# Conformer LayerNorm issued between the groups of the branch-A merge, and per-layer parameter vectors in two buffers

## The chip, the cores and the metric

The kernel runs on all 8 cores of one Trainium2 chip. Each core computes one of the 8 sequences of the batch from the first layer to the last, with no exchange between cores. The metric is the device time of the slowest core, in microseconds (us). A core has five engines with a queue each: PE (TensorE, matrix multiplication), DVE (VectorE), ACT (ScalarE), POOL (GpSimd, which here only issues the weight transfers) and SP (SyncE, which issues the other transfers).

## What is computed

The reference is a trunk of four layers over x of 2048 positions by 1024 channels (per sequence). Each layer has four token mixers A to D, merged by sigmoid gates, then a squared-ReLU MLP and a gated per-layer embedding. The change concerns mixer A, the conformer branch, and its merge:

```python
def mixer_block(h, w_in, ...):
    proj = h @ w_in
    a_in, pool_in, sc_in, g_in, gate_in = jnp.split(proj, SPLITS, axis=-1)
    a, a_gate = jnp.split(a_in, 2, axis=-1)
    ya = causal_depthwise_conv(a * jax.nn.sigmoid(a_gate), conf_dw) + conf_dw_b   # 31 taps, 512 channels
    ya = jax.nn.silu(layer_norm(ya, conf_ln_g, conf_ln_b))
    ...                                                        # yb, yc, yd
    z = jnp.einsum('bskw,kwd->bskd', branches, w_branch)       # 512 -> 1024 for each branch
    gates = jax.nn.sigmoid(gate_in.reshape(B, S, N_BRANCH, D_MODEL))
    merged = jnp.sum(gates * z, axis=2)
    return merged @ w_out

for i in range(DEPTH):                                         # DEPTH = 4
    x = x + mixer_block(rms_norm(x, norm_mix[i]), ...)
    x = x + jnp.square(jax.nn.relu(rms_norm(x, norm_mlp[i]) @ w_up[i])) @ w_down[i]
    x = x + (p[i] @ w_ple[i]) * jax.nn.sigmoid(rms_norm(x, norm_ple[i]) @ w_ple_gate[i])
return rms_norm(x, norm_final)
```

## The kernel before

Channels lie on the 128 partitions and positions on the free axis; positions are cut into 4 tiles (`tt`) of 512. The residual `xT`, its normalised copy `hT` and the merged sum `M_sb` stay on the chip for the whole run. `M_sb` serves two purposes: as `ya32` it holds mixer A's convolution output in float32 (4 channel blocks `c`), and as `Mb` the merged sum in bfloat16 (8 channel blocks `j`) over the same bytes. Weights come in slabs of 512 KB (float32 in memory) through a ring of `NSLOT` = 5 slots, in the order in which the program asks for them; the slot of a slab is refilled when the last matmul that reads it is done.

The program is written as a list of operations (`P.op`) with the data that each reads and writes. There is no scheduler: every engine executes its operations in the order in which the Python code calls `P.op`, and a semaphore wait is put before an operation whose data another engine makes. So the order of the calls is the order on each engine.

A layer runs these steps one after the other: parameters, RMS norm, `branch_A`, `merge(l, 0)`, `branch_B`, `merge(l, 1)`, and so on to `out_proj`, `ffn` and `ple`. In `branch_A` the projections come first (L270, L271). Then the convolution: channel block 0 on DVE as 31 taps over all 2048 positions (L289, L292), blocks 1 to 3 on PE as products with diagonal matrices (L316). Then the LayerNorm in two functions for each tile:

- `S1(tt)`: ACT copies and squares the 4 blocks to bfloat16 (L340, L342, 8 operations), and PE sums them over the channels by products with a matrix of ones into two PSUM banks (L344, L346, 8 matmuls).
- `S23(tt)`: ACT takes the mean out of the first bank (L351), DVE the variance (L353, L355), ACT the square root (L358), DVE the reciprocal (L360), then for each block DVE subtracts and multiplies (L363, L365) and ACT applies Silu and writes the result to `G_sb` (L367).

The calls stand as `S1(0) S1(1) S23(0) S1(2) S23(1) S1(3) S23(2) S23(3)`, and behind them `merge(l, 0)`. A merge has 32 groups, one for each tile and channel block: 8 matmuls for the gate from `hT`, 4 for the branch from `G_sb`, both by the helper line L189; ACT takes the sigmoid of the gate into one of two `TF` buffers (L392), and DVE multiplies it with the branch product into `Mb` (L395, in merge 0). Slab pairs are the outer loop, tiles the inner one. PSUM has 8 banks, handed out in turn by `next_bank`; a group takes two, so a merge can have four groups under way. Square root, Silu and Sigmoid each need another table on ACT, loaded by an operation of its own (ACT_TABLE_LOAD); copying and squaring need none.

Of the kernel before, what the change touches and what calls it, by code (L numbers as in the profile page):

```python
# [6 lines left out]
F32 = mybir.dt.float32  # L7
# [5 lines left out]
S = 2048  # L13
# [8 lines left out]
NSLOT = 5  # L22
# [60 lines left out]
def build_program(n_layers, first_layer=0, do_final=True, dbg_steps=None):  # L83
# [26 lines left out]
    Mb = Mraw[:].bitcast(BF16).rearrange("p (a b) -> p a b", b=S)  # L110
    ya32 = Mraw[:].rearrange("p (a b) -> p a b", b=S)
# [3 lines left out]
    D3 = sb("diag3_sb", [128, 2, 3, 128], BF16)  # L115
    Traw = sb("T_sb", [128, 4128], F32)
# [5 lines left out]
    vecs = sb("vecs_sb", [128, DEPTH * NV], F32)  # L122
# [18 lines left out]
    def next_bank():  # L141
        b = state["bank"]
        state["bank"] = (b + 1) % 8
        return b
# [20 lines left out]
    def Mkeys_b(j, tt):  # L165
        return [("M", j * 4 + tt)]

    def Mkeys_f(c, tt):
        return [("M", c * 8 + tt * 2), ("M", c * 8 + tt * 2 + 1)]

    def vcol(l, c):
        return vecs[:, l * NV + c:l * NV + c + 1]
# [23 lines left out]
    def load_consts():  # L196
        P.op("sp", lambda e: e.dma_start(out=vecs[:], in_=vecs_d[:, :]), writes=[("vecs",)], dma="vecs")
# [26 lines left out]
    def norm_tt(l, gcol, tt, final=False):  # L224
        if True:
# [12 lines left out]
            for j in range(NJ):  # L238
                if final:
# [3 lines left out]
                        reads=[("x", j, tt), ("TF", tf), ("vecs",)], writes=[("x", j, tt)])  # L243
                else:
# [3 lines left out]
                        reads=[("x", j, tt), ("TF", tf), ("vecs",)], writes=[("h", j, tt)])  # L248
# [8 lines left out]
    def branch_A(l):  # L257
# [6 lines left out]
        for cp in range(2):  # L264
# [14 lines left out]
            if cp == 0:  # L279
# [5 lines left out]
                def mk_tap(k):  # L285
                    wk = vcol(l, V_CW + k)
                    src = G[:, 0, GP - 30 + k:GP - 30 + k + S]
                    if k == 0:
                        return lambda: P.op("dve", lambda e: e.tensor_scalar(  # L289
                            out=ya32[:, 0, :], in0=src, scalar1=wk, scalar2=vcol(l, V_CB + 0), op0=ALU.mult, op1=ALU.add),  # L290
                            reads=g_rd + [("vecs",)], writes=y_wr)
                    return lambda: P.op("dve", lambda e: e.scalar_tensor_tensor(  # L292
                        out=ya32[:, 0, :], in0=src, scalar=wk, in1=ya32[:, 0, :], op0=ALU.mult, op1=ALU.add),
                        reads=g_rd + [("vecs",)] + y_wr, writes=y_wr)
                for k in range(31):
                    dve_taps.append(mk_tap(k))
        for c in range(1, 4):
            banks = [next_bank() for _ in range(TT)]
            for grp in range(4):
# [23 lines left out]
            for tt in range(TT):  # L323
                P.op("act", lambda e, c=c, tt=tt, b=banks[tt]: e.activation(
                    out=ya32[:, c, ts(tt)], in_=ps[b][:], func=AF.Identity, bias=vcol(l, V_CB + c)),
                    reads=[("ps", banks[tt]), ("vecs",)], writes=Mkeys_f(c, tt))
# [3 lines left out]
        def S1(tt):  # L330
            buf = tt % 2
            b1 = next_bank()
            b2 = next_bank()
            lnb[tt] = (b1, b2)
            for c in range(4):
# [13 lines left out]
        def S23(tt):  # L349
# [11 lines left out]
            for c in range(4):  # L361
                tf = next_tf()
                P.op("dve", lambda e, tf=tf, c=c, tt=tt: e.tensor_tensor(out=TF[:, tf, :], in0=ya32[:, c, ts(tt)], in1=LNM[:], op=ALU.subtract),  # L363
# [5 lines left out]
                     reads=[("TF", tf), ("vecs",)], writes=[("G", c, tt)])  # L369

        S1(0)
        S1(1)
        S23(0)
        S1(2)
        S23(1)
        S1(3)
        S23(2)
        S23(3)

    def merge(l, k):  # L380
        for jp in range(NJ // 2):
# [3 lines left out]
            for tt, j in [(tt, j) for tt in range(TT) for j in (2 * jp, 2 * jp + 1)]:  # L385
                bgt = next_bank()
# [7 lines left out]
                if k == 0:  # L394
                    P.op("dve", lambda e, tf=tf, b=bz, j=j, tt=tt: e.tensor_tensor(out=Mb[:, j, ts(tt)], in0=ps[b][:], in1=TF[:, tf, :], op=ALU.mult),  # L395
# [271 lines left out]
    if do_final:  # L667
        rmsnorm(0, V_NF, final=True)
# [130 lines left out]
```

How the kernel before makes its waits and increments, by code:

```python
    def emit(eng_name, e):  # L698
        waited = {}
        for o in P.ops[eng_name]:
            for d in o.deps:
                sem, val = d.sig
                key = id(sem)
                if waited.get(key, 0) < val:
                    e.wait_ge(sem, val)
                    waited[key] = val
            if o.fn is None:
                continue
            ins = o.fn(e)
            if o.sig is not None:
                if o.dma is not None:
                    ins.then_inc(o.sig[0], 16)
                else:
                    ins.then_inc(o.sig[0], 1)
```

## Time and profile before

| what | value |
|---|---|
| runs before, median (lowest to highest) | 5787.01 us of 3 (5764.67 to 6144.93) |
| the profiled execution: its own time | 5764.61 us |
| its span on the slowest core (core 5) | 5763.0 us |
| spans of the 8 cores | 5756.8 to 5763.0 us |
| mean granted TensorE clock of the cores | 0.951 to 0.953 |
| PE busy | 5302.4 us, 92% of the span |
| DVE busy | 2916.6 us, 51% |
| ACT busy | 1424.1 us, 25% |
| chain that ended last, by engine | PE 86%, DVE 6%, ACT 5%, issue 2%, DMA 1% |

The profiled execution is almost the fastest of the runs shown; 1.6 us of it lie outside the span. PE sets the pace of most of the time. The share of busy time is a mean over stages with different limits. The trace gives times within the span, and line numbers are those of the kernel before unless the text says "after".

### The profile page before, as it was taken

The numbers are of one execution on the slowest core, as the hardware profiler recorded it, in microseconds if no ns is written. First come the engines' busy times: TensorE is split into PE (matmuls) and PEld (weight loads), VectorE is DVE, ScalarE is ACT, GpSimd is POOL, SyncE is SP. The second block draws the span as 40 slices with busy tenths as digits, with TensorE's granted clock in tenths as the row PEclk, the third lists the DMA queues.
The fourth block names the chain that finished last, engine by engine and source line by source line (L and its number), as shares of the span: only waits on it lengthen the run. The fifth ranks groups of instructions, "written<-read, shape, count | busy, mean of one in ns | idle before, by whom it ended". The sixth has DMA issues, their size and how long they took to land.

```text
span 5763.0 us, 73035 instructions; the slowest of 8 cores (5756.8 to 5763.0 us)
## 1 busy us (share of the span) xinstructions
PE 5302.4 (92%) x24292; PEld 2381.2 (41%) x24292; DVE 2916.6 (51%) x3965; ACT 1424.1 (25%) x2337; POOL 287.7 (5%) x342
## 2 busy tenths in 40 slices
PE   6699999999869999999896999999989699999996
PEld 2244544444324454444332445444434244544442
DVE  5624555346752365534684336544477433664446
ACT  2322112122232212221324221221131422122123
POOL 0000000000000000000000000000000000000000
PEclk9899999999879999999997999999989799999997
DMA  5022333331202332323210232323221123222331
GB/s 98 1 30 34 41 32 37 37 42 27 33 4 30 37 37 28 44 37 45 27 24 11 30 37 36 37 35 40 37 35 15 15 30 38 33 37 37 40 40 64
DMA packets 323564, 198.10 MB, mean 34 GB/s; under 512 B 6144, under 2 KB 318464, under 8 KB 321152
## 3 DMA queue, kind: packets, MB, share of 16 engines
q0 software_dynamic: 320032, 175.20, 25.1%
q1 hardware_dynamic: 3168, 18.23, 1.0%
q8 instruction: 206, 3.38, 0.2%
q14 instruction: 158, 1.29, 0.1%
HBM read 360.19 MB, written 8.39 MB: 64 GB/s over the span
## 4 chain that ended last, share of the span: by engine, by line
PE 86%; DVE 6%; ACT 5%; issue 2%; DMA 1%; DVEq 0%; ACTq 0%; SPq 0%
PE ps L189 78%; PE ps L316 6%; ACT TB_sb L229 2%; PE ps L231 2%; DVE LNR_sb L360 1%; DVE TF_sb L236 1%; DVE hT_sb L245 1%; ACT T_sb L342 1%; DMA xT_sb<-xT 1%; DVE TF_sb L363 1%; ACT T_sb L340 1%; DVE T_sb L536 0%; DVE small_sb L528 0%; DVE TF_sb L365 0%; ACT L367 0%
## 5 line engine op out<-in xcount | busy, mean ns | idle before, releaser
L189 PE MATMUL ps<-hT_sb,ring_sb 128*128 128x512 bf16 x12800 | 2942.3, 383 | 105.4 <-ACT TF_sb L392 47.5
L189 PEld LDWEIGHTS ps<-hT_sb,ring_sb 128*128 128x128 bf16 x12800 | 1258.8, 99 | 1637.6 <-issue 171.8
L189 PE MATMUL ps<-M_sb,ring_sb 128*128 128x512 bf16 x5120 | 1123.3, 382 | 0.0
L189 PEld LDWEIGHTS ps<-M_sb,ring_sb 128*128 128x128 bf16 x5120 | 504.3, 99 | 611.2 <-issue 17.2
L591 ACT ACTIVATE TF_sb<-ps 128x512 f32<-128x512 f32 x512 | 306.1, 598 | 1247.0 <-PE ps L189 1219.7
L593 DVE TENSOR_TENSOR M_sb<-ps,TF_sb 128x512 bf16<-128x512 f32 x512 | 353.1, 692 | 507.5 <-ACT TF_sb L591 507.5
L618 DVE TENSOR_TENSOR xT_sb<-ps,xT_sb 128x512 f32<-128x512 f32 x512 | 349.9, 691 | 455.8 <-PE ps L189 455.7
L392 ACT ACTIVATE TF_sb<-ps 128x512 f32<-128x512 f32 x512 | 305.8, 598 | 977.5 <-PE ps L189 970.2
L189 PE MATMUL ps<-G_sb,ring_sb 128*128 128x512 bf16 x2048 | 530.0, 381 | 0.0
L398 DVE TENSOR_TENSOR TF_sb<-ps,TF_sb 128x512 f32<-128x512 f32 x384 | 265.6, 692 | 497.8 <-PE ps L189 484.7
L229 ACT ACTIVATE TB_sb<-xT_sb 128x512 bf16<-128x512 f32 x416 | 240.7, 623 | 477.7 <-PE ps L231 425.8
L316 PE MATMUL ps<-G_sb,diag_sb 128*128 128x512 bf16 x1488 | 329.3, 384 | 17.8 <-DVE diag_sb L304 17.8
L231 PE MATMUL ps<-TB_sb,ones_sb 128*128 128x512 bf16 x416 | 192.7, 492 | 128.5 <-ACT TB_sb L229 118.1
L189 PEld LDWEIGHTS ps<-G_sb,ring_sb 128*128 128x128 bf16 x2048 | 201.9, 99 | 246.5 <-issue 8.5
L400 DVE TENSOR_TENSOR M_sb<-M_sb,TF_sb 128x512 bf16<-128x512 bf16 x384 | 266.1, 693 | 40.9 <-DVE TF_sb L398 1.4
L292 DVE SCALAR_TENSOR_TENSOR M_sb<-G_sb,vecs_sb,M_sb 128x2048 f32<-128x2048 bf16 x120 | 281.6, 2347 | 4.9 <-DVE M_sb L292 0.5
L245 DVE SCALAR_TENSOR_TENSOR hT_sb<-xT_sb,vecs_sb,TF_sb 128x512 bf16<-128x512 f32 x384 | 258.7, 746 | 5.4 <-DVE TF_sb L236 0.5
L236 DVE RECIPROCAL TF_sb<-TF_sb 128x512 f32<-128x512 f32 x52 | 174.2, 3349 | 137.7 <-ACT TF_sb L234 137.7
L180 POOL DMA_DIRECT2D ring_sb<-w_in x128 | 112.5, 885 | 2427.3 <-PE ps L189 2426.8
L316 PEld LDWEIGHTS ps<-G_sb,diag_sb 128*128 128x128 bf16 x1488 | 145.5, 98 | 201.6 <-issue 28.7
L395 DVE TENSOR_TENSOR M_sb<-ps,TF_sb 128x512 bf16<-128x512 f32 x128 | 87.8, 691 | 227.1 <-PE ps L189 213.8
L231 PEld LDWEIGHTS ps<-TB_sb,ones_sb 128*128 128x128 bf16 x416 | 41.8, 100 | 275.9 <-issue 270.2
(100 smaller groups left out, 2378.1 us busy)
## 6 DMA issues: line engine op xcount, KB each, us to landing
ring_sb<-w_in POOLq DMA_DIRECT2D x128, 512.0 KB, 9.3
ring_sb<-w_up POOLq DMA_DIRECT2D x64, 512.0 KB, 5.9
ring_sb<-w_down POOLq DMA_DIRECT2D x64, 512.0 KB, 5.9
ring_sb<-w_branch POOLq DMA_DIRECT2D x32, 512.0 KB, 6.3
xT_sb<-xT SPq DMA_DIRECT2D x8, 1024.0 KB, 21.7
ring_sb<-w_out POOLq DMA_DIRECT2D x16, 512.0 KB, 7.3
ring_sb<-w_ple_gate POOLq DMA_DIRECT2D x16, 512.0 KB, 7.6
outT<-xT_sb SPq DMA_DIRECT2D x8, 1024.0 KB, 12.1
```

The source lines that it names most:

```text
L189: ins = e.matmul(out_ap, lhsT=l, rhs=r, start=(i == 0), stop=(i == n - 1))
L229: P.op("act", lambda e, j=j, tt=tt, tb=tb: e.activation(out=TB[:, tb, :], in_=xT[:, j, ts(tt)], func=AF.Square), reads=[("x", j, tt)], wri ...
L231: P.op("pe", lambda e, j=j, tb=tb, bank=bank: e.matmul(ps[bank][:], lhsT=ones[:], rhs=TB[:, tb, :], start=(j == 0), stop=(j == NJ - 1)), r ...
L245: P.op("dve", lambda e, j=j, tt=tt, tf=tf: e.scalar_tensor_tensor(out=hT[:, j, ts(tt)], in0=xT[:, j, ts(tt)], scalar=vcol(l, gcol + j), in ...
L292: return lambda: P.op("dve", lambda e: e.scalar_tensor_tensor(out=ya32[:, 0, :], in0=src, scalar=wk, in1=ya32[:, 0, :], op0=ALU.mult, op1= ...
L316: ins = e.matmul(ps[banks[tt]][:], lhsT=DG[:, half, i, :], rhs=G[:, c, c0:c0 + TW], start=(k == 0), stop=(k == 30))
L392: P.op("act", lambda e, tf=tf, b=bgt: e.activation(out=TF[:, tf, :], in_=ps[b][:], func=AF.Sigmoid), reads=[("ps", bgt)], writes=[("TF", tf)])
L398: P.op("dve", lambda e, tf=tf, b=bz: e.tensor_tensor(out=TF[:, tf, :], in0=ps[b][:], in1=TF[:, tf, :], op=ALU.mult), reads=[("ps", bz), (" ...
L400: P.op("dve", lambda e, tf=tf, j=j, tt=tt: e.tensor_tensor(out=Mb[:, j, ts(tt)], in0=Mb[:, j, ts(tt)], in1=TF[:, tf, :], op=ALU.add), read ...
L591: P.op("act", lambda e, tf=tf, bank=bank: e.activation(out=TF[:, tf, :], in_=ps[bank][:], func=AF.Relu), reads=[("ps", bank)], writes=[("T ...
L593: P.op("dve", lambda e, tf=tf, bank=bank, oc=oc, tt=tt: e.tensor_tensor(out=Mb[:, oc, ts(tt)], in0=ps[bank][:], in1=TF[:, tf, :], op=ALU.m ...
L618: P.op("dve", lambda e, bank=bank, j=j, tt=tt: e.tensor_tensor(out=xT[:, j, ts(tt)], in0=ps[bank][:], in1=xT[:, j, ts(tt)], op=ALU.add), r ...
```

## The change

The edit has five parts.

1. The LayerNorm calls leave `branch_A`, which now returns the two functions `S1` and `S23`. A new function `merge0` takes the place of `merge(l, 0)`. It asks for all six slabs of the merge first, calls `S1(0)`, `S23(0)`, `S1(1)`, and then goes through the 32 groups with tiles as the outer loop. Behind the fourth group of tile `tt` it calls `S23(tt + 1)` and `S1(tt + 2)`, as far as there are such tiles. The body of a merge group is the same as before.
2. While `merge0` runs, banks 6 and 7 belong to `S1`, and the merge groups take turns over banks 0 to 5.
3. `M_sb` is laid out by tile first, so that the bfloat16 blocks of a tile cover the float32 blocks of the same tile only. DVE's 31 taps now write 4 pieces of 512 in place of one of 2048.
4. The ring gets a sixth slot. Space for it comes from the parameter vectors, of which two layers are kept in place of four, and from the second buffer of the short convolution's diagonals (`D3`).
5. The vectors of a layer are loaded by a transfer of their own, issued by SP ahead of the previous layer's `out_proj`; those of the first layer are issued behind the loads of x, where they stood ahead of them.

```diff
-NSLOT = 5
+NSLOT = 6
...
-    Mb = Mraw[:].bitcast(BF16).rearrange("p (a b) -> p a b", b=S)
-    ya32 = Mraw[:].rearrange("p (a b) -> p a b", b=S)
+    Mb = Mraw[:].bitcast(BF16).rearrange("p (t j b) -> p j t b", t=TT, j=NJ, b=TW)
+    ya32 = Mraw[:].rearrange("p (t c b) -> p c t b", t=TT, c=4, b=TW)
...
-    D3 = sb("diag3_sb", [128, 2, 3, 128], BF16)
+    D3 = sb("diag3_sb", [128, 1, 3, 128], BF16)
...
-    vecs = sb("vecs_sb", [128, DEPTH * NV], F32)
+    vecs = sb("vecs_sb", [128, 2, NV], F32)
...
     def next_bank():
-        b = state["bank"]
-        state["bank"] = (b + 1) % 8
+        nb = state.get("nb", 8)
+        b = state["bank"] % nb
+        state["bank"] = (b + 1) % nb
         return b
...
+    def load_vecs(l):
+        P.op("sp", lambda e: e.dma_start(out=vecs[:, l % 2, :], in_=vecs_d[:, l * NV:(l + 1) * NV]),
+             writes=[("vecs", l % 2)], dma="vecs%d" % (l % 2))
...
                     return lambda: P.op("dve", lambda e: e.scalar_tensor_tensor(
-                        out=ya32[:, 0, :], in0=src, scalar=wk, in1=ya32[:, 0, :], op0=ALU.mult, op1=ALU.add),
-                        reads=g_rd + [("vecs",)] + y_wr, writes=y_wr)
+                        out=ya32[:, 0, :, :], in0=src, scalar=wk, in1=ya32[:, 0, :, :], op0=ALU.mult, op1=ALU.add),
+                        reads=g_rd + [("vecs", l % 2)] + y_wr, writes=y_wr)
...
         def S1(tt):
             buf = tt % 2
-            b1 = next_bank()
-            b2 = next_bank()
+            b1, b2 = 6, 7
             lnb[tt] = (b1, b2)
...
+        return S1, S23
+
+    def merge0(l, S1, S23):
+        k = 0
+        slabs = {}
+        for key in ("g0", "b0", "g1", "g2", "b1", "g3"):
+            i = int(key[1])
+            if key[0] == "g":
+                slabs[key] = slab_in(l, 4096 + k * 1024 + i * 256)
+            else:
+                slabs[key] = load_slab(w_br_d[l, k, :, i * 512:i * 512 + 512].rearrange("(kc p) j -> p kc j", p=128), 512)
+        state["nb"] = 6
         S1(0)
+        S23(0)
         S1(1)
-        S23(0)
-        S1(2)
-        S23(1)
-        S1(3)
-        S23(2)
-        S23(3)
+        for tt in range(TT):
+            for j in range(NJ):
+                sg, vg = slabs["g%d" % (j // 2)]
+                sbr, vb = slabs["b%d" % (j // 4)]
+                merge_group(l, k, j, tt, sg, vg, sbr, vb)
+                if j == 3:
+                    if tt + 1 < TT:
+                        S23(tt + 1)
+                    if tt + 2 < TT:
+                        S1(tt + 2)
+        state["nb"] = 8
```

How this moves operations is seen on two engines. In the listings below each row is a run of like operations, with the line, the operation, and what it writes and reads; `ps` is a PSUM bank, `T_sb` what `S1` hands to PE.

ACT before, from the last operation of `S1(3)` to the merge: the LayerNorm of tiles 2 and 3, then all 32 sigmoids (L392).

```order
L342 ACTIVATE T_sb<-M_sb 128x512
L351 ACTIVATE LNM_sb<-ps 128x512
L358 ACTIVATE LNR_sb<-LNR_sb,eps_sb 128x512
L367 ACTIVATE G_sb<-TF_sb,vecs_sb 128x512 x4
...
L392 ACTIVATE TF_sb<-ps 128x512 x32
```

ACT after, from the end of `S1(1)` to the sigmoids behind `S1(2)` (L418 is the sigmoid, L354 the mean, L361 the square root, L370 the Silu, L343 and L345 copy and square, four times each).

```order
L345 ACTIVATE T_sb<-M_sb 128x512
L418 ACTIVATE TF_sb<-ps 128x512 x4
L354 ACTIVATE LNM_sb<-ps 128x512
L361 ACTIVATE LNR_sb<-LNR_sb,eps_sb 128x512
L370 ACTIVATE G_sb<-TF_sb,vecs_sb 128x512 x4
L343 ACTIVATE T_sb<-M_sb 128x512
...
L418 ACTIVATE TF_sb<-ps 128x512 x8
```

The sigmoids of four groups now stand ahead of the LayerNorm of tile 1, and the copies and squares of tile 2 stand behind that LayerNorm and ahead of the next sigmoids; before, no sigmoid stood between any of them.

PE before, from the last matmuls of `S1(3)` into the merge (the bank numbers are shown here: eight banks in turn).

```order
L344 MATMUL ps7<-T_sb,ones_sb 128x512
L346 MATMUL ps0<-T_sb,ones_sb 128x512
L189 MATMUL ps1<-hT_sb,ring_sb 128x512 x8
L189 MATMUL ps2<-G_sb,ring_sb 128x512 x4
```

PE after, at the fourth group of tile 0 and what follows it (L347 and L349 are the sums of `S1(2)`, four times each).

```order
L194 MATMUL ps1<-hT_sb,ring_sb 128x512 x8
L194 MATMUL ps2<-G_sb,ring_sb 128x512 x4
L347 MATMUL ps6<-T_sb,ones_sb 128x512
L349 MATMUL ps7<-T_sb,ones_sb 128x512
...
L194 MATMUL ps3<-hT_sb,ring_sb 128x512 x8
L194 MATMUL ps4<-G_sb,ring_sb 128x512 x4
```

The eight sums of tile 2 now stand in PE's queue between the fourth and the fifth group of tile 0; before, all 32 sums of a layer stood ahead of the first group.

## Rows read from the trace of the kernel before

**Rows 1.** The page's chain that ended last: share of the span by line.

```profile
PE ps L189 78%; PE ps L316 6%; ACT TB_sb L229 2%; PE ps L231 2%; DVE LNR_sb L360 1%; DVE TF_sb L236 1%; DVE hT_sb L245 1%; ACT T_sb L342 1%; DMA xT_sb<-xT 1%; DVE TF_sb L363 1%; ACT T_sb L340 1%; DVE T_sb L536 0%; DVE small_sb L528 0%; DVE TF_sb L365 0%; ACT L367 0%
```

**Rows 2.** The chain in order of time: start us, length us, what (layers 0 and 1).

```profile
125.05 82.23 PE ps L316 x372
...
1543.99 82.39 PE ps L316 x372
...
1706.91 405.08 PE ps L189 x1932
```

**Rows 3.** Layer 0 by stretch: PE, PEld, DVE, ACT, POOL busy; PEclk; DMA.

```profile
217.00:232.00 15.00, 0.00 (x0) 0.00 (x0) 9.90 (x11) 6.94 (x9) 0.00 (x0) 0.61 0.00 0
232.00:255.40 23.40, 8.10 (x16) 1.76 (x17) 9.95 (x11) 15.13 (x25) 0.00 (x0) 0.50 0.00 1
255.40:270.80 15.40, 9.24 (x37) 3.75 (x35) 9.95 (x11) 7.04 (x9) 0.00 (x0) 0.83 0.00 1
270.80:288.00 17.20, 4.94 (x13) 1.70 (x14) 10.09 (x12) 8.65 (x10) 0.00 (x0) 0.60 0.00 0
```

**Rows 4.** ACT in order of time, layer 0: start us, us, operation, count.

```profile
207.96 0.62 ACT L340 ACTIVATE T_sb<-M_sb 128x512 bf16<-128x512 f32 x1
...
216.28 0.58 ACT L351 ACTIVATE LNM_sb<-ps 128x512 f32<-128x512 f32 x1
...
231.41 0.61 ACT L340 ACTIVATE T_sb<-M_sb 128x512 bf16<-128x512 f32 x1
...
250.77 0.61 ACT L340 ACTIVATE T_sb<-M_sb 128x512 bf16<-128x512 f32 x1
...
285.79 1.28 ACT L392 ACT_TABLE_LOAD   x1
```

**Rows 5.** PE in order of time, layer 0, same columns.

```profile
211.84 0.59 PE L344 MATMUL ps<-T_sb,ones_sb 128*128 128x512 bf16 x1
...
255.17 0.59 PE L346 MATMUL ps<-T_sb,ones_sb 128*128 128x512 bf16 x1
255.55 3.05 PE L189 MATMUL ps<-hT_sb,ring_sb 128*128 128x512 bf16 x8
...
259.30 1.89 PE L189 MATMUL ps<-hT_sb,ring_sb 128*128 128x512 bf16 x8
...
287.83 3.57 PE L189 MATMUL ps<-hT_sb,ring_sb 128*128 128x512 bf16 x8 [12.22 <-ACT TF_sb L392]
291.19 1.44 PE L189 MATMUL ps<-G_sb,ring_sb 128*128 128x512 bf16 x4
292.47 1.89 PE L189 MATMUL ps<-hT_sb,ring_sb 128*128 128x512 bf16 x8
...
362.40 7.07 PE L189 MATMUL ps<-hT_sb,ring_sb 128*128 128x512 bf16 x32
```

**Rows 6.** PE in order of time, layer 1, at the same place.

```profile
1674.54 1.89 PE L189 MATMUL ps<-hT_sb,ring_sb 128*128 128x512 bf16 x8
...
1677.13 1.89 PE L189 MATMUL ps<-hT_sb,ring_sb 128*128 128x512 bf16 x8
```

**Rows 7.** All of PE's waits, longest first: us in total, times, longest.

```profile
PE ps L344 <- ACT T_sb L340: 128.1, 12, 15.6
...
PE ps L189 <- issue: 1.6, 4, 0.4
```

**Rows 8.** Groups by line and shape: busy us, mean ns, idle before.

```profile
L292 DVE SCALAR_TENSOR_TENSOR M_sb<-G_sb,vecs_sb,M_sb 128x2048 f32<-128x2048 bf16 x120 | 281.6, 2347 | 4.9 <-DVE M_sb L292 0.5
...
L245 DVE SCALAR_TENSOR_TENSOR hT_sb<-xT_sb,vecs_sb,TF_sb 128x512 bf16<-128x512 f32 x384 | 258.7, 746 | 5.4 <-DVE TF_sb L236 0.5
...
L553 DVE SCALAR_TENSOR_TENSOR TF_sb<-ps,vecs_sb,cst_sb 128x512 f32<-128x512 f32 x64 | 47.8, 747 | 11.7 <-PE ps L189 11.6
...
L289 DVE TENSOR_SCALAR M_sb<-G_sb,vecs_sb 128x2048 f32<-128x2048 bf16 x4 | 5.3, 1337 | 0.0
```

**Rows 9.** ACT's sigmoid by line and shape, same columns.

```profile
L392 ACT ACTIVATE TF_sb<-ps 128x512 f32<-128x512 f32 x512 | 305.8, 598 | 977.5 <-PE ps L189 970.2 <-DVE M_sb L400 5.1 <-DVE M_sb L395 2.1
```

**Rows 10.** DMA from 321 to 340 us: two slabs issued together, median us to landing.

```profile
ring_sb<-w_in POOLq DMA_DIRECT2D x2, 512.0 KB, 8.7
```

More of the change, by code:

```diff
@@ L324, in branch_A @@
                 P.op("act", lambda e, c=c, tt=tt, b=banks[tt]: e.activation(
-                    out=ya32[:, c, ts(tt)], in_=ps[b][:], func=AF.Identity, bias=vcol(l, V_CB + c)),
-                    reads=[("ps", banks[tt]), ("vecs",)], writes=Mkeys_f(c, tt))
+                    out=ya32[:, c, tt, :], in_=ps[b][:], func=AF.Identity, bias=vcol(l, V_CB + c)),
+                    reads=[("ps", banks[tt]), ("vecs", l % 2)], writes=Mkeys_f(c, tt))
         emit_taps(31)
@@ L399, in merge @@
                          reads=[("ps", bz), ("TF", tf)], writes=[("TF", tf)])
-                    P.op("dve", lambda e, tf=tf, j=j, tt=tt: e.tensor_tensor(out=Mb[:, j, ts(tt)], in0=Mb[:, j, ts(tt)], in1=TF[:, tf, :], op=ALU.add),
+                    P.op("dve", lambda e, tf=tf, j=j, tt=tt: e.tensor_tensor(out=Mb[:, j, tt, :], in0=Mb[:, j, tt, :], in1=TF[:, tf, :], op=ALU.add),
                          reads=[("TF", tf)] + Mkeys_b(j, tt), writes=Mkeys_b(j, tt))
@@ L424, in load_layer_params @@
                 op0=ALU.mult, op1=ALU.add),
-                reads=[("ps", bank), ("cst",), ("vecs",)], writes=[("cst",)])
+                reads=[("ps", bank), ("cst",), ("vecs", l % 2)], writes=[("cst",)])
     def branch_B(l):
@@ L477, in branch_B @@
                                                                        scale=vcol(l, V_PS + g)),
-                     reads=[("ps", bank), ("vecs",)], writes=[("G", g, tt)])
+                     reads=[("ps", bank), ("vecs", l % 2)], writes=[("G", g, tt)])
     def branch_C(l):
@@ L508, in branch_C @@
                 b4 = next_bank()
-                pairs = [(D3[:, db, k, :], prod[:, 8 + tt * TW - 2 + k:8 + tt * TW - 2 + k + TW]) for k in range(3)]
-                rd = [("D3", db)] + Tkeys(po + 16 + tt * 1024 - 4, 1024 + 4)
+                pairs = [(D3[:, 0, k, :], prod[:, 8 + tt * TW - 2 + k:8 + tt * TW - 2 + k + TW]) for k in range(3)]
+                rd = [("D3", 0)] + Tkeys(po + 16 + tt * 1024 - 4, 1024 + 4)
                 mm_group(ps[b3][:], pairs, rd, b3)
@@ L571, in out_proj @@
                 bank = next_bank()
-                pairs = [(v[:, kc, (j % 2) * 128:(j % 2) * 128 + 128], Mb[:, kc, ts(tt)]) for kc in range(NJ)]
+                pairs = [(v[:, kc, (j % 2) * 128:(j % 2) * 128 + 128], Mb[:, kc, tt, :]) for kc in range(NJ)]
                 rd = [("ring", s)]
@@ L592, in ffn @@
                          reads=[("ps", bank)], writes=[("TF", tf)])
-                    P.op("dve", lambda e, tf=tf, bank=bank, oc=oc, tt=tt: e.tensor_tensor(out=Mb[:, oc, ts(tt)], in0=ps[bank][:], in1=TF[:, tf, :], op=ALU.mult),
+                    P.op("dve", lambda e, tf=tf, bank=bank, oc=oc, tt=tt: e.tensor_tensor(out=Mb[:, oc, tt, :], in0=ps[bank][:], in1=TF[:, tf, :], op=ALU.mult),
                          reads=[("ps", bank), ("TF", tf)], writes=Mkeys_b(oc, tt))
@@ L612, in ffn @@
                     bank = next_bank()
-                    pairs = [(v[:, kc, (j % 2) * 128:(j % 2) * 128 + 128], Mb[:, kc, ts(tt)]) for kc in range(NJ)]
+                    pairs = [(v[:, kc, (j % 2) * 128:(j % 2) * 128 + 128], Mb[:, kc, tt, :]) for kc in range(NJ)]
                     rd = [("ring", s)]
```

54 lines of the change are left out of this document (30 added, 24 removed).

## The prediction

> **What bounds the kernel now.** I read the chain that ended last first: 78% of the span is PE in its matmul helper and 6% PE in the convolution, so time is won only where PE stands still [rows 1]. The chain in order of time shows where. In layer 0 the convolution ends at 125.05 + 82.23 = 207.28 and the unbroken run of matmuls begins at 287.83; in layer 1 the two are 1626.38 and 1706.91, so each layer has the same 80.5 us hole [rows 2, 5]. The table by stretch says that PE is not busy for most of it, and that the granted clock falls to 0.50 to 0.61 there, about half rate, 1.2 GHz [rows 3]. Of the LayerNorm, PE's own part is small; its largest single wait in the whole program is for S1's copies on ACT, 12 waits, 128.1 us [rows 7].
>
> A clean measure for the change is the stretch from 207.96, ACT's first S1 operation, to 362.40, where branch B's projections begin [rows 4, 5]. It holds the LayerNorm and 32 merge groups. A group at full rate costs 2.59 us: the 27 groups from 292.47 to 362.40 take 69.93 [rows 5]. So 83 us of the 154 are merge matmuls and some 70 are exposed. That is the prize: 4 x 70 = 280 us, 4.9%.
>
> The LayerNorm is a chain over two engines in strict program order. From ACT's mean of tile 0 (216.28) to the first S1 operation that stands behind its Silus (231.41) it takes 15.13 us; one tile with its S1 takes 250.77 - 231.41 = 19.36 [rows 4]. Neither engine is full there (DVE 9.95 of 23.4 us) [rows 3]: it is latency, not work.
>
> **The change, part by part.** The question is what PE does while that chain runs. In the new order, S1(tt + 2)'s eight sums stand on PE between groups 4 and 5 of tile tt. Their data come from ACT operations that stand behind the Silus of S23(tt + 1). So PE can't begin group 5 before the chain of tile tt + 1 is through, though group 5 needs nothing from it. I walk through layer 0 with the durations of before.
>
> Start. S1(0)'s last sum into the mean's bank starts at 211.84 and takes 0.59, so the mean can start at about 212.5 [rows 5]. 15.13 later, 227.6, ACT reaches S1(1). From S1's first operation to the first merge matmul behind its sums it was 255.55 - 250.77 = 4.78 [rows 4, 5], so the merge begins at 232.4.
>
> First group of a burst. In layer 0 the clock was still low and the group took 259.30 - 255.55 = 3.75; in layer 1 at the same place it took 1677.13 - 1674.54 = 2.59 [rows 5, 6]. I take the middle, 3.17, and keep both ends. Four groups: 3.17 + 3 x 2.59 = 10.9, to 243.3.
>
> Stall. The fourth gate product ends 0.86 (4 of a group's 12 matmuls) before the group; its sigmoid takes 0.60 [rows 9]; then 15.13 of chain, then 4.78. With 0.3 as an estimate for DVE's product of that group, which now stands ahead of the variance, PE stalls 0.60 + 15.13 + 4.78 + 0.3 - 0.86 = 20.0, to 263.3. Eight groups, 3.17 + 7 x 2.59 = 21.3, to 284.6; the same stall, to 304.6; eight groups, to 325.9. S23(3) has no S1 behind it, so PE runs on until it is out of banks: six banks are three groups, 7.8, to 333.7. The next group needs a bank that the sigmoid behind S23(3) frees. The mean starts at 325.9 - 0.86 + 0.60 = 325.6, ACT comes to that sigmoid's table load at 341.1 (15.13 + 0.3), and PE restarted 287.83 - 285.79 = 2.04 after such a load: 343.1, a stall of 9.4. Nine groups are left, the first at low clock as at 287.83 (4.64): 4.64 + 8 x 2.59 = 25.4. The merge ends at 368.5, where it ended at 362.4 before.
>
> So the chain is as serial as it was. Before, the last two LayerNorms ran over four early merge groups; now PE's holes (24.4 at the beginning, 20, 20, 9.4) add up to what they were, with one more clock ramp. **Sum: +6.1 us a layer, +24 in four layers;** by the ends of the first group (2.59 or 3.75, three bursts) 4.4 to 7.8 a layer, +18 to +31.
>
> Tables on ACT. The change adds three sigmoid loads a layer, 12 in all, 1.28 each [rows 4], since Sigmoid now comes back after each tile. They fall while PE runs on its three groups of bank credit (7.8 us), so I count 0; without that cover 15.4. PE was back 2.04 us after such a load began, with the sigmoid in between, so little is lost beside the 1.28 [rows 4, 5]. The Trainium skill, "ScalarE: Activation LUTs", section "What ACT_TABLE_LOAD costs", puts a drain of 1.38 beside each load of 1.28 and so 2.66 on a switch, and asks in "Table sets: the hidden batching unit" to batch calls by table set, which speaks against this order; by it the uncovered cost would be 31.9. The 2.04 leaves no room for that drain.
>
> Taps in four pieces: 8 taps stand ahead of the convolution's first diagonals, so a slower form would show. A 512-element operation in 4 pieces took 747 ns against 746 in one [rows 8]: 0. The first tap of a layer runs faster than the others (1337 against 2347 ns); if it lost that, 1.0 us x 4 = 4.0 [rows 8]. I take 0.
>
> Sixth slot: PE's list of waits has no wait for a ring transfer at all, and its last entry is 1.6 us of issue [rows 7]: nothing to gain, 0. All slabs of merge 0 now live to its last tile, so branch B's first slab is asked for after group (3, 1), six groups or 15.5 us ahead of its use, and two slabs together took 8.7 us to land [rows 10]: hidden, with 6.8 to spare.
>
> Vectors and D3: the first layer's vectors come behind x and ahead of a parameter transfer that the same DVE operation needs anyway; the later ones are issued a stage ahead. D3's next fill stands behind a DVE product that already waits for the matmuls that read it. All 0.
>
> The profiled execution took 5764.61; with +24 it is 5789. The median of the runs shown is 22 higher, 5811 with the change. I predict the middle, **5800 us**.
>
> **Rivals.** (1) It does hide, as a reordering of this kind could: PE gets past the sums, or they come early enough, and all three inner holes go with their ramps: 20.0 + 20.0 + 9.4 + 2 x 0.58 + 2.05 = 52.6 a layer. The merge ends at 316, 46.5 earlier than before, 186 in all: 5579 to 5601, -3.2%. For it: hT, the slabs and G of the tile are all ready. Against: the listed order, and the 12 waits at just this place. It would pass 2% (115 us, about what a measurement of this kernel can tell from no change) if 35 of the 49.4 us went. Chance 0.06.
>
> (2) Slower: the clock does not come back inside the bursts. Bursts of 11 to 29 us between holes could run at 1.2 GHz throughout, where a group takes 12 x 0.42 = 5.05 (8 matmuls from 287.83 to 291.19 are 0.42 each [rows 5]). For the 23 groups ahead of the last hole that is 23 x 2.46 - 1.7 = 54.9 a layer, 219 in all: 6008 to 6031, +4.2%. It decides from 9 slow groups a layer on. Against: in both layers the second group already ran at full rate [rows 5, 6]. The Trainium skill, "TensorE: Matmul & The Clock Gate", section "HAM oscillation — how this bites in real kernels", tells of a kernel that falls back to half clock in every wait between bursts and pays for it in each burst; the fall agrees with 0.50 to 0.61 here [rows 3], the full-rate second group speaks against more than a ramp. Chance 0.07.
>
> (3) Branch B's slabs come late: eight cores now ask for them in one burst, and if they need 25 us rather than 8.7, PE waits 9.5 a layer, 38 in all: 5827 to 5849. Chance 0.05.
>
> (4) Half of it hides, say because PE's holes begin later than I think: -25 a layer, -100: 5689 to 5711. Nothing in the rows speaks for it. Chance 0.04.
>
> **How the numbers follow.** The forecast has 0.78: 5783 (+18 on the profiled execution) to 5842 (+31 on the median), with the two exposed costs (15.4 and 4.0) 5861. Below, the start may land x a little earlier with less ahead of it, and the 0.3% between executions of one kernel is 17: 5765. The range that holds 8 in 10 takes these ends and no more of the rivals than (3): 5760 to 5862. Faster by over 2%: rival 1 and a little of 4, 0.07. Slower: rival 2 and some of the unknowns together, 0.08. Within 2%: 0.85.
>
> **What would show it.** Right: from the first copy of S1(0) to branch B's projections some 160 us a layer in place of 154.4; PE idle ahead of S1's first sum three times a layer, 15 to 17 us each, twice between the fourth and the fifth group of a tile, ended by ACT's copy; one hole of some 9 us three groups after the fourth group of tile 2, ended by a sigmoid; 16 sigmoid table loads in merge 0 in place of 4. Wrong: sums of S1(2) that start less than 10 us after the fourth group (rival 1), a granted clock near 0.5 in the bursts (rival 2), PE waiting for a slab at the start of branch B (rival 3), or taps that grow longer than 2.35 us.

## The result and the profile after

| what | before | after |
|---|---|---|
| median of the runs | 5764.85 us of 10 | 5848.77 us of 9 |
| lowest run | 5761.23 us | 5817.27 us |
| ratio after to before | | 1.0125, interval 1.0099 to 1.015 |

With the change the kernel is some 57 to 87 us slower here. The forecast was 5800 us, with +24 for the change itself. The time lies inside the range, but the extra is two to four times what was forecast. Executions in which a whole die ran at a low clock for long (up to 6507 us) are left out of all comparisons, and the profiled one of after has such a die (cores 0 to 3), so it is read on cores 4 to 7.

The table of spans and mean granted clocks of after:

```profile
core 4: 5816.6 us, clock 0.944
core 5: 5812.7 us, clock 0.944
core 6: 5789.5 us, clock 0.949
core 7: 5787.1 us, clock 0.949
```

Two cores end 26 us behind the other two at the same program. Core 7 is the place to compare with the walk of the prediction: its span is 5787.1, and the sum was 5763.0 + 24. Its chain in order of time for layer 0 answers to [rows 2] (start us, length us, what); "x48" is four merge groups:

```profile
204.78 0.88 PE ps L320 x4
...
231.04 10.99 PE ps L194 x48
...
262.08 21.19 PE ps L194 x96
...
303.32 21.05 PE ps L194 x96
...
341.59 30.43 PE ps L194 x133
```

The convolution ends at 204.78 + 0.88 = 205.66, 1.62 earlier than before. Shifted by that, the walk said 230.8, 261.7, 303.0 and 341.5 for the first merge matmuls behind the four holes. The chain counts a piece only from the end of the one before it; PE in order of time on the same core, which answers to [rows 5], has the starts themselves: 230.83, 261.87, 303.12 and 341.59. The bracket is PE's idle time and what ended it:

```profile
226.81 0.59 PE L347 MATMUL ps<-T_sb,ones_sb 128*128 128x512 bf16 x1 [15.49 <-ACT T_sb L343]
...
230.83 2.55 PE L194 MATMUL ps<-hT_sb,ring_sb 128*128 128x512 bf16 x8
...
257.86 0.59 PE L347 MATMUL ps<-T_sb,ones_sb 128*128 128x512 bf16 x1 [15.84 <-ACT T_sb L343]
...
261.87 2.39 PE L194 MATMUL ps<-hT_sb,ring_sb 128*128 128x512 bf16 x8
...
299.10 0.58 PE L347 MATMUL ps<-T_sb,ones_sb 128*128 128x512 bf16 x1 [15.84 <-ACT T_sb L343]
...
303.12 2.25 PE L194 MATMUL ps<-hT_sb,ring_sb 128*128 128x512 bf16 x8
...
341.59 3.46 PE L194 MATMUL ps<-hT_sb,ring_sb 128*128 128x512 bf16 x8 [9.46 <-ACT TF_sb L418]
...
366.46 7.07 PE L194 MATMUL ps<-hT_sb,ring_sb 128*128 128x512 bf16 x32
```

Three holes ended by S1's copy and one of 9.46 ended by a sigmoid, as written down; branch B follows without a wait. From ACT's first copy (206.33) to branch B it takes 160.1 us, where it took 154.4 [rows 4, 5] and 160.5 was forecast. PE's waits on core 7, the answer to [rows 7] (us in total, times, longest):

```profile
PE ps L347 <- ACT T_sb L343: 194.8, 16, 16.2
...
PE ps L194 <- ACT TF_sb L418: 38.1, 4, 9.8
```

So the new order does on the chip what the walk says, and in layer 0 it costs 5.7 where 6.1 was forecast. The rest is on the other cores. The table by stretch of core 4, from the end of the last hole of layer 0 (PE, PEld, DVE, ACT, POOL busy; PEclk; DMA; GB/s):

```profile
342.00:352.00 10.00, 9.06 (x34) 3.79 (x35) 3.36 (x5) 3.24 (x7) 0.00 (x0) 0.77 0.00 0
352.00:400.00 48.00, 48.00 (x186) 19.96 (x185) 9.48 (x35) 14.88 (x24) 5.88 (x7) 0.81 0.72 78
400.00:500.00 100.00, 100.00 (x385) 41.47 (x383) 28.36 (x57) 20.64 (x34) 3.51 (x4) 0.81 0.17 16
...
512.00:520.00 8.00, 8.00 (x39) 3.63 (x37) 4.15 (x6) 1.79 (x3) 0.88 (x1) 1.00 0.32 30
```

PE waits for nothing there, and its clock stands at 0.81, neither of its two levels, for some 160 us. PE in order of time on core 4 shows what it does to a group of 12 matmuls: 2.59 us (347.14 to 349.73) becomes 3.15 (352.61 to 355.76).

```profile
347.14 1.89 PE L194 MATMUL ps<-hT_sb,ring_sb 128*128 128x512 bf16 x8
...
349.73 2.00 PE L194 MATMUL ps<-hT_sb,ring_sb 128*128 128x512 bf16 x8
...
352.61 2.27 PE L194 MATMUL ps<-hT_sb,ring_sb 128*128 128x512 bf16 x8
...
355.76 2.27 PE L194 MATMUL ps<-hT_sb,ring_sb 128*128 128x512 bf16 x8
```

I call this a spell. The chain's longest piece shows its price: 383.64 us on core 4 against 354.96 on core 7 for the same 1704 matmuls, 28.7. Cores 4 and 5 have it together. In the eight executions of after that are compared, which have no trace, cores end at 5782 to 5791, at 5813 to 5819, at 5841 to 5852, or at 5899. By the size of these steps that is 0, 1, 2 or 4 spells. Each of the eight had at least one somewhere, and the slowest core is the time. Before, of eight executions in this set, one stood at 5787 and seven at 5761 to 5767.

### The profile page after: what moved, and what is told of

It is laid out like the page before. It is cut to its first block, busy times and chain, and to the rows that moved or that the text cites. A ratio compares the mean times of both kernels' runs of the same rounds, so it can differ in the third digit from the quotient of the medians.

```text
span 6408.7 us, 72575 instructions; the slowest of 8 cores (5787.1 to 6408.7 us)
## 1 busy us (share of the span) xinstructions
PE 5899.6 (92%) x23825; PEld 2534.2 (40%) x24292; DVE 2919.5 (46%) x3965; ACT 1437.5 (22%) x2349; POOL 287.7 (4%) x342
## 4 chain that ended last, share of the span: by engine, by line
PE 88%; DVE 5%; ACT 3%; issue 2%; DMA 1%; DVEq 0%; SPq 0%; ACTq 0%
PE ps L194 79%; PE ps L320 6%; PE ps L235 1%; ACT TB_sb L233 1%; DVE LNR_sb L363 1%; DVE TF_sb L240 1%; DVE hT_sb L249 1%; DMA xT_sb<-xT 1%; DVE TF_sb L366 0%; PE ps L347 0%; PE ps L349 0%; DVE T_sb L562 0%; DVE TF_sb L368 0%; DVE small_sb L554 0%; ACT L370 0%
## 5 line engine op out<-in xcount | busy, mean ns | idle before, releaser
L194 PE MATMUL ps<-hT_sb,ring_sb 128*128 128x512 bf16 x12528 | 3280.3, 418 | 78.0 <-ACT TF_sb L418 33.0
L194 PEld LDWEIGHTS ps<-hT_sb,ring_sb 128*128 128x128 bf16 x12800 | 1343.1, 105 | 1858.2 <-issue 1302.0
L194 PE MATMUL ps<-M_sb,ring_sb 128*128 128x512 bf16 x5020 | 1230.7, 409 | 7.1
L194 PEld LDWEIGHTS ps<-M_sb,ring_sb 128*128 128x128 bf16 x5120 | 530.7, 104 | 698.4 <-issue 401.2
L194 PE MATMUL ps<-G_sb,ring_sb 128*128 128x512 bf16 x2005 | 589.5, 419 | 3.3
L418 ACT ACTIVATE TF_sb<-ps 128x512 f32<-128x512 f32 x512 | 305.2, 597 | 1132.3 <-PE ps L194 1108.4
L320 PE MATMUL ps<-G_sb,diag_sb 128*128 128x512 bf16 x1459 | 379.0, 427 | 20.3 <-DVE diag_sb L308 17.8
L194 PEld LDWEIGHTS ps<-G_sb,ring_sb 128*128 128x128 bf16 x2048 | 216.1, 106 | 293.5 <-issue 218.2
L320 PEld LDWEIGHTS ps<-G_sb,diag_sb 128*128 128x128 bf16 x1488 | 158.5, 107 | 240.8 <-issue 197.6
L347 PE MATMUL ps<-T_sb,ones_sb 128*128 128x512 bf16 x64 | 35.4, 553 | 195.6 <-ACT T_sb L343 194.7
```

What stands on the lines that cost most here:

```text
L194: ins = e.matmul(out_ap, lhsT=l, rhs=r, start=(i == 0), stop=(i == n - 1))
L320: ins = e.matmul(ps[banks[tt]][:], lhsT=DG[:, half, i, :], rhs=G[:, c, c0:c0 + TW], start=(k == 0), stop=(k == 30))
L418: P.op("act", lambda e, tf=tf, b=bgt: e.activation(out=TF[:, tf, :], in_=ps[b][:], func=AF.Sigmoid), reads=[("ps", bgt)], writes=[("TF", tf)])
```

## Experiments

There were three theories at first. A: the holes of the new order set off the spells. B: another part of the change does (the sixth slot, the taps in pieces, the vectors). C: they are chance of the chip. Two came later. D: spells come to any dense stretch (one without waits) of any kernel, at the chip's own time. A2: some chips are prone, and then only behind holes. Where no trace was read, a spell is counted by its size: cores that end some 16 us or more behind the others. Four sets were run, each on one chip with its own runs of the kernel before.

### The changed kernel again, four times

No edit. It asks whether the 57 to 87 us come back.

> The changed kernel once more, as the yardstick of this set. In its profile the cores without a disturbance span 5787 to 5790 us, as the sum of the prediction had it (5763 + 24), but cores 4 and 5 span 29 us more: from about 350 to 510 us after the start, behind the last hole of layer 0's first merge, their granted clock is 0.81 and a merge group takes 3.15 us in place of 2.59. I call such a stretch a spell. Theory A: the holes that the new order cuts into the first merge set off spells on pairs of cores, and the slowest core decides the time. It expects 5817 to 5850 again, the core spans 5787 plus whole multiples of some 29. Theory B: spells come from another part of the change (the sixth ring slot with its bunched transfers, the vectors); same time. Theory C: spells are chance of the chip used and have nothing to do with the change; then this run may show none, 5790.

> The changed kernel a third time. In the set before this one it took 5791 to 5793 us with no spell on any core (1.0047 of before), so theory A has fallen in its plain form: the holes alone don't set spells off. And the finer order showed spells at 70 us and at 5390 us, far from the first merge. Theory D: spells are an event of the chip at hand that any dense stretch of PE can meet; the change has no part in them; then this kernel and the kernel before have them alike within one set, or neither has: 5788 to 5793 without them, 5817 and more with them. Theory A2: a chip that has them has them with the holes only: 5817 or more here while the kernel before and the old order stay at 5763 to 5769 in the same set.

> The changed kernel a fourth time, as partner of the next one. What is settled by now: without a spell it takes 5787 to 5793, 1.0047 of before. What is open is why its first set had a spell on some pair of cores in nearly every execution and the two sets after that hardly any. Theory D (spells are an event of the chip at hand): 5788 to 5793, or, on a chip that has them, 5817 and more with the kernel before showing them too. Theory A2 (a chip that has them meets them behind the holes): 5817 and more here, with the kernel before at 5763 to 5767 in the same set.

> The changed kernel on one more chip. Three sets gave 5787 to 5793 us without a spell and spells about as rare as in the kernel before, at places all over the program (65, 3200 and 5630 us in one execution). Theory D: the same again, or spells in all kernels of the set. Theory A2: if this chip has spells often, they come in this kernel and not in the old order: 5817 to 5850 against 5763 to 5769.

| run | ratio to before | times without a spell | with one |
|---|---|---|---|
| e1 | 1.0047 (1.0034 to 1.0061) | 5791.0 to 5793.3 | none of 5 |
| e5 | 1.0071 (1.0042 to 1.0101) | 5791.3 | 5820.4, 1 of 2 |
| e9 | 1.0059 (1.0033 to 1.0086) | 5791.1 to 5792.0 | 5820.9, 1 of 4 |
| e12 | 1.0046 (1.0031 to 1.0061) | 5791.4 to 5792.1 | none of 3 |

The forecast +24 is a ratio of 1.0042. Without spells the times are met within 5 us (5764.7 + 24 = 5789): the change costs some 27 us, a ratio of 1.0046 or 1.0047. The +57 to 87 came back in none of the four sets. Two executions of 14 had spells, against eight of eight in the first set. In the profile of e9 one lies in layer 2; core 0 and, at the same place, core 2, by stretch:

```profile
3200.00:3350.00 150.00, 149.01 (x566) 62.28 (x576) 39.20 (x93) 35.48 (x57) 8.82 (x11) 0.81 0.33 38
```

```profile
3200.00:3350.00 150.00, 150.00 (x701) 68.19 (x700) 52.22 (x113) 41.91 (x68) 10.28 (x12) 1.00 0.36 43
```

Same program, same place, 0.81 on one and 1.00 on the other: the program alone doesn't decide it. In that execution others lay on core 4 from 65 us, ahead of any LayerNorm, and on core 6 from some 5620 us. The place of the one on core 0 speaks for A, however: PE came back from the fourth hole of layer 2's merge 0 at 3190.06, and its matmuls grew longer from the third group on, some 7 us later, as on core 4 in the first set (back at 342.94, longer from 349.73).

### The LayerNorm and merge 0 in their old order, all other parts kept

```diff
...
-            b1, b2 = 6, 7
+            b1 = next_bank()
+            b2 = next_bank()
...
-        return S1, S23
+        S1(0)
+        S1(1)
+        S23(0)
+        S1(2)
+        S23(1)
+        S1(3)
+        S23(2)
+        S23(3)
...
-        steps = [... lambda: hold.update(a=branch_A(l)), lambda: merge0(l, *hold["a"]),
+        steps = [... lambda: branch_A(l), lambda: merge(l, 0),
...
```

> The changed kernel with the LayerNorm and the first merge put back in the order of before; the layout by tiles, the sixth slot and the vectors by layer stay. Theory A: no spells beyond those of before and no holes in the merge: 5760 to 5770 us, within 0.2% of before on the same chip. Theory B: spells stay: 5790 to 5850, with core spans of 5763 plus multiples of 29. Theory C: as many spells as the kernel before has on this chip.

> The old order of LayerNorm and first merge with the layout, the sixth slot and the vectors of the change, again, as the partner of the changed kernel in the same set. Theory D: spells in this kernel as often as in the changed one; without any 5766 to 5769. Theory A2: 5766 to 5769 even where the changed kernel shows 5817 or more.

> The old order with the other parts of the change, in the same set: 5766 to 5769 without a spell. Theory D: spells as often as in the changed kernel. Theory A2: none, whatever the changed kernel shows.

Ratios 1.0001 (0.9989 to 1.0014), 1.0011 (0.9998 to 1.0025) and 1.0003 (0.9990 to 1.0016). Without spells the times are 5765.6 to 5769.1, some 2 to 4 us above before and 24 below the changed kernel of the same set. So sixth slot, vectors, single `D3` and taps in pieces cost some 3 us together, where 0 was counted, and 24 of the 27 is the order. One of 18 executions, 5792.1, had spells by the size of its steps (+28 on cores 4 and 5, +16 on 6 and 7). It had none of the new holes, so spells don't need them. It had the other parts of the change; that they set spells off (B) finds no support, since one of the kernel before stood at 5790.8 too.

### The holes filled with idle products

66, 70, 70 and 38 products that nobody reads (ones with `hT`, into bank 6) stand in the four holes of a layer. They are extra work, and nothing is left out.

```diff
+    def fill(n): ... e.matmul(ps[6][:], lhsT=ones[:], rhs=hT[:, 0, 0:TW], start=True, stop=True)
...
         S23(0)
+        fill(66)
         S1(1)
...
                     if tt + 2 < TT:
+                        fill(70)
                         S1(tt + 2)
+                if j == 6 and tt == 2:
+                    fill(38)
```

> The changed kernel with idle work in PE's holes of the first merge: ahead of the sums of S1(1) 66, ahead of those of S1(2) and S1(3) 70 each, and behind group (2, 6) 38 products of the matrix of ones with hT into bank 6, which nobody reads. They fit into holes of 15.5, 15.8, 15.8 and 9.5 us at 0.216 us each, so nothing waits for them. Theory A in its narrow form (the step from standstill to full rate sets a spell off): the four ramps of a layer go too (3 x 0.58 + 2.05 = 3.8 us a layer), so cores at 5772, no spells, time 5772 to 5780. A in a wide form (it is the dense work that counts, and the holes only shift it): spells stay or grow, 5800 to 5850. Theory B: spells as in the changed kernel, 5800 to 5835. Theory C: as before on this chip.

> The changed kernel with PE's holes of the first merge filled with idle products, in the same set: 5775 to 5778 without a spell. If the changed kernel shows spells here and theory A2 holds, this one shows none, since PE has no standstill left in the merge; by theory D it shows as many.

5775.3 to 5777.9 and 5775.4 to 5777.5 us; ratios 1.0020 (1.0009 to 1.0032) and 1.0019 (1.0008 to 1.0031), no spell in 13 executions. That fits A and D alike, since the changed kernel itself had few by then. PE on core 7 of e3, in order of time:

```profile
241.83 15.27 PE L380 MATMUL ps<-hT_sb,ones_sb 128*128 128x512 bf16 x70 [0.46 <-ACT LNM_sb L354]
...
339.71 1.89 PE L194 MATMUL ps<-hT_sb,ring_sb 128*128 128x512 bf16 x8 [1.25 <-ACT TF_sb L430]
...
363.02 7.07 PE L194 MATMUL ps<-hT_sb,ring_sb 128*128 128x512 bf16 x32
```

The merge group behind the fourth hole runs at full rate at once (8 matmuls 1.89, not 3.46). The mean granted clock is 0.971, not 0.949. From ACT's first copy (206.53) to branch B it takes 156.5 us, 3.6 less a layer. So the clock's way back behind the four holes costs some 15 us in four layers. The kernel before pays such ways back too, and even without them the changed kernel ends some 11 us behind it: the rest is the length of the chain in its new places. Useless work on PE makes the changed kernel faster by 15 us, but not faster than before.

### The sums of S1 moved behind group 8 on PE

```diff
...
-                        S1(tt + 2)
+                        S1(tt + 2, sums=False)
+                if j == 7 and tt + 2 < TT:
+                    S1(tt + 2, acts=False)
```

> The changed kernel with the eight sums of S1(tt + 2) moved on PE alone, from behind the fourth group of tile tt to behind its eighth; ACT's order stays. Worked out from the rows of before: PE now runs three more groups on its bank credit (7.8 us) before it stands still; it is free when ACT has gone through the LayerNorm (15.13 + 0.3), the eight copies and squares (8 x 0.52) and the sigmoid's table load and restart (2.04), so the hole is 13.6 us in place of 20, but the clock ramp behind it is the long one (4.64 for the first group). A tile cycle takes 38.3 us in place of 41.3, twice a layer: 6 us a layer, 24 in all: 5764 to 5768 us, level with before. If the place of the sums on PE were the whole cause of the holes, they would be gone and the time 5620 to 5650; if they had no part, 5788.

The ratio is 0.9999 (0.9987 to 1.0011), times 5760.7 to 5767.7. PE on core 0 in order of time:

```profile
265.41 3.51 PE L194 MATMUL ps<-hT_sb,ring_sb 128*128 128x512 bf16 x8 [13.60 <-ACT TF_sb L422]
303.24 3.37 PE L194 MATMUL ps<-hT_sb,ring_sb 128*128 128x512 bf16 x8 [13.60 <-ACT TF_sb L422]
336.77 3.57 PE L194 MATMUL ps<-hT_sb,ring_sb 128*128 128x512 bf16 x8 [9.45 <-ACT TF_sb L422]
```

PE gets past the sums, takes its three groups of bank credit, and then waits 13.6 us for a sigmoid that stands on ACT behind the four Silus and the copies. That wins the 27 us back (5791.3 to some 5764) and no more. The prediction named PE's queue as what holds the fifth group; behind it ACT's queue holds it too, as it had said itself for tile 3.

### Many more holes

A chain of five reciprocals on DVE, a copy on ACT and a product on PE, 48 times in merges B to D, adds as many holes of some 20 us in front of dense stretches. It is work of no use to the output.

```diff
...
+                if tt == TT - 1 and j % 2 == 1:
+                    hole()
...
```

> The changed kernel with twelve more holes a layer: in the merges of branches B, C and D, behind every eight groups, DVE runs a memset and five reciprocals of a spare tile, ACT copies it, and PE has to take one product of it before its next group. Each hole is 1.5 us until DVE is through with the last group, 0.3 + 5 x 3.27 on DVE, 0.8 on ACT, some 19 us, plus 0.4 for the product and about 1.2 of clock ramp: 48 x 20.7 = 994, so 6780 us on a core without a spell. It has four times the holes of the changed kernel (64 against 16). Theory A2: spells come with the holes, so most executions have some, the core spans apart by 20 to 30 us and multiples in pairs. Theory D: as rare as in the other kernels of the set.

One execution could be compared, 6895.65 us, with all spans at 6890.6 to 6893.9. That is 116 above the 6780 of the expectation. PE's waits on core 7 give

```profile
PE ps L418 <- ACT TB_sb L416: 976.6, 48, 20.7
```

20.3 a hole where 19 were put in, 64 in all; the other 50 or so were not followed up. No core is 29 us behind another. With four times as many holes (64 for 16), A should have shown many spells, and it showed none. One execution is little; with the four sets above, A in its plain form is left with the first set and with the place of the spell on core 0 in e9.

### The LayerNorm in fine steps between the groups

If the order on ACT and PE is what costs, finer steps should take the holes away. The variance of tile `n` is taken one tile ahead, its square root behind group 1, the products in place in `ya32` behind groups 2 and 3, the Silus behind group 5, the copies of S1 spread over four groups, its sums behind group 7:

```diff
...
+                if n < TT:
+                    if j == 0:
+                        ln_root(n)
+                    if j == 1:
+                        ln_norm(n, (0, 1))
+                    if j == 2:
+                        ln_norm(n, (2, 3))
+                    if j == 4:
+                        ln_silu(n)
+                if m < TT:
+                    if 1 <= j <= 3:
+                        S1(m, acts=(j - 1,), sums=False)
+                    if j == 5:
+                        S1(m, acts=(3,), sums=False)
+                    if j == 6:
+                        S1(m, acts=False)
+                    if j == 7:
+                        ln_var(m)
```

> The interleave cut finer: the LayerNorm of the next tile is issued in steps, each behind another merge group (square root behind group 1, the subtractions and products in place behind groups 2 and 3, Silu behind group 5, copies and squares of the tile after that one block at a time, its sums behind group 7), so that PE never meets a sum whose data are not there. By the durations of before PE starts the merge at 227.9 us in layer 0 and then runs 32 groups and 16 sums without a hole: 314 in place of 362.4, 48 a layer, 193 in all: 5570 to 5580 on a core without a spell. Theory A: one long hole a layer is left, as many restarts as a quarter of the changed kernel's, so few spells: 5570 to 5600. Theory B: spells as in the changed kernel: 5600 to 5640. If the holes were not what the order of the sums makes them, the time would stay near 5780.

> The finer order again. In its first set, executions took 5573 to 5604 us: 5569 to 5574 on cores without a spell (the sum was 5572), one spell on two pairs of cores. Expected again: 5572 to 5576 without spells, 0.967 of before; theory D lets a spell add some 20 to 30 on any chip that has them, in this kernel as in the others.

> The finer order a third time, to settle by how much it beats both kernels: 5572 to 5577 us without a spell, 0.967 of the kernel before on the same chip.

Ratios 0.9686 (0.9659 to 0.9713) and 0.9670 (0.9651 to 0.9689); of e8 two executions, 5574.3 and 5577.0, are too few for an interval. Without spells it is 5573 to 5577 on all three chips: some 190 us faster than before. PE on core 7 of e11, all waits between the convolution and branch B that are over 1 us, and the start of branch B:

```profile
209.01 0.38 PE L349 MATMUL ps<-T_sb,ones_sb 128*128 128x512 bf16 x1 [1.45 <-ACT T_sb L344]
...
217.84 0.58 PE L349 MATMUL ps<-T_sb,ones_sb 128*128 128x512 bf16 x1 [2.03 <-ACT T_sb L344]
...
227.22 1.23 PE L194 MATMUL ps<-G_sb,ring_sb 128*128 128x512 bf16 x4 [4.38 <-ACT G_sb L378]
...
314.80 7.07 PE L194 MATMUL ps<-hT_sb,ring_sb 128*128 128x512 bf16 x32
```

From ACT's first copy (208.25) to branch B it takes 106.6 us, not 160.1. Four times 53.5 is 214, and 5791.5 - 214 is 5577.5, for the 5573 to 5577 measured. It is near the time that the first rival gave (5579 to 5601): the prize was there, and the change's order left it.

This kernel tells of spells too. In the profile of e4, cores 0 to 3 had some and cores 4 to 7 end as without one; by stretch, core 2 and then core 7:

```profile
80.00:120.00 40.00, 40.00 (x154) 16.57 (x153) 17.85 (x19) 7.16 (x12) 1.77 (x2) 0.81 0.22 27
```

```profile
80.00:120.00 40.00, 40.00 (x187) 18.19 (x186) 23.73 (x24) 8.37 (x14) 1.77 (x2) 1.00 0.24 27
```

It stands in the first projections of layer 0, ahead of every LayerNorm, and in a kernel without the holes. One execution of the kernel before had steps of that size on that chip (5790.8, cores 0 to 3 later by some 15 to 30). A2 falls with these. D fits all of the four sets, but it doesn't say why the first set had so many.

## Why the prediction was half right

**Start and bursts.** Merge at 230.8 forecast, 230.83 measured; four groups 10.9 against 10.99 in the chain; eight 21.3 against 21.19 and 21.05. The middle of the two first groups, 3.17, came out near the 3.25, 3.09 and 2.95 of PE's order of time (230.83 to 234.08, 261.87 to 264.96, 303.12 to 306.07); it had been taken without a reason, so that is luck. The walk's rivals fall: three waits of 15 to 16 us ahead of the sums (1 and 4), only the first group of a burst slow (2), branch B without a wait for a slab (3).

**Stalls.** From the end of one burst to the start of the next, both in the chain, 262.08 - 242.03 = 20.05 and 303.32 - 283.27 = 20.05, for 20.0; the sigmoid's 9.46 for 9.4. So PE waits where the prediction said and for what it said.

**End.** Layer 160.1 for 160.5, span of core 7 5787.1 for 5787. Four further sets gave 5791 to 5793 for 5789: +27, of which the order is 24, as forecast.

**Tables.** The sigmoid's line has 20 loads in all merges (core 7; ns of one, first and last start); in order of time, four stand in each layer's merge 0, so 16 of the 20 are the ones forecast:

```profile
L418 ACT ACT_TABLE_LOAD  x20: 1283/1283/1283, 233.5 to 5026.8; - x20
```

The twelve added ones fall in the bank credit and cost nothing that the starts of the bursts would show. The fourth start, behind a load and a sigmoid, came at 341.59 for 341.5. ACT in order of time there:

```profile
338.72 0.82 ACT L370 ACTIVATE G_sb<-TF_sb,vecs_sb 128x512 bf16<-128x512 f32 x1 [0.58 <-DVE TF_sb L368]
339.55 1.28 ACT L418 ACT_TABLE_LOAD   x1
340.85 1.09 ACT L418 ACTIVATE TF_sb<-ps 128x512 f32<-128x512 f32 x2
```

The Trainium skill, "ScalarE: Activation LUTs", section "What ACT_TABLE_LOAD costs", puts a drain of 1.38 beside each load; the trace doesn't agree, since 0.01 us passes ahead of this load and 0.02 behind it.

**Taps, slot, vectors, `D3`.** Counted 0, and some 3 us by the runs with the old order; which of the parts costs them was not followed up. The taps of after keep their durations, the answer to [rows 8]:

```profile
L296 DVE SCALAR_TENSOR_TENSOR M_sb<-G_sb,vecs_sb,M_sb 128x2048 f32<-128x2048 bf16 x120 | 281.6, 2347 | 5.3 <-DVE M_sb L296 0.9
...
L293 DVE TENSOR_SCALAR M_sb<-G_sb,vecs_sb 128x2048 f32<-128x2048 bf16 x4 | 5.3, 1338 | 0.0
```

**The step that failed: from the core to the time.** "The median of the runs shown is 22 higher, 5811 with the change. I predict the middle" took the 22 as a spread that stays as it is, and "the 0.3% between executions of one kernel is 17" as its size. No run shows the 0.3%: seven of the eight executions of before lie between 5761 and 5767, which is 0.1%. Nor was the 22 a spread: 5787 was one execution of three, whose extra has the size of a spell. Spells come on pairs of cores, in steps of up to some 30 us, of which the slowest core counts, and the prediction had no term for them. In the first set after took one to four of them per execution. That put 62 on 5787 where the prediction put 11 on 5789. The rows of before had nothing of this: its eight cores ended within 6.2 us of each other.

**The range.** That the time lies inside it is luck. Its upper end rests on "5842 (+31 on the median)", but the 5811 from which that counts has the +24 in it already: the median of 5787 and 31 make 5818, and 5837 with the two exposed costs. Put right, the sum ends below the 5848.77 measured; the third rival (5849) just reaches it, by a wait for slabs that the trace doesn't have.

**What stays open.** Why the first set of after had a spell in each of eight executions and before in one of eight. On three chips, in four sets, after had them in 2 of 14, the old order with the other parts in 1 of 18, and fine steps in 1 of 9. The numbers are small, and an execution of the old order at 5831.9 us, which is left out, has cores 52 to 67 us behind the others. That something of the chip and the order together made spells so frequent in the first set can't be excluded; it was not seen again. The 1.0125 is thus the change's +0.47% and this.

## What to carry to other kernels

When work is put between groups of matmuls, walk every in-order queue that it stands in: a matmul group that needs nothing from it still waits if its sums stand ahead on PE or its sigmoid behind them on ACT; moving one of the two only moves the hole, and only steps small enough for the bank credit take it away. Forecast the program on one core, and the time of eight cores apart from it: read the span of each core before a median is taken for a level.

## What was not expected of the hardware

The granted clock has a level of 0.81 beside the two of 1.2 and 2.4 GHz. In the spells that were traced it stood for some 130 to 220 us on two neighbouring cores (0 and 1, 2 and 3, 4 and 5, or 6 and 7), with a merge group at 3.15 us where it is 2.59, and cost some 17 to 32 us each. It came from 65, 70, 350, 3200, 5390 and 5620 us of the program on, while other cores ran the same matmuls at 1.00. It can last far longer: in the profiled execution of after, cores 0 and 1 are at this level in the stretches without waits from 66 to 4152 us; 2 and 3 are at 1.00 in theirs up to 2388 and at 0.81 behind that. Core 0 and then core 2 by stretch:

```profile
1100.00:1105.00 5.00, 5.00 (x20) 2.07 (x19) 1.62 (x3) 1.65 (x3) 0.00 (x0) 0.81 0.93 102
```

```profile
1100.00:1105.00 5.00, 5.00 (x25) 2.24 (x23) 2.03 (x3) 0.00 (x0) 0.00 (x0) 1.00 0.84 105
```

The kernel with the fine steps had such a long stretch too (core 0 of e8 from 69 to 3484 us), so the holes are not needed for it. That the spells and the long stretches have one cause was not shown.

The Trainium skill, "TensorE: Matmul & The Clock Gate", section "Seeing it yourself", knows a third state at 13/16, which is this level, but for a whole die; the rows above show pairs of cores, with the rest of the die at full clock.
